# Threshold search of a sparse attention: flip words in PSUM, and the bits of the second search placed anew

**Trace summary.** One profiled execution on the slowest core, in us unless ns is written; L12 is line 12 of the kernel. 1 busy time (PEld: TensorE's weight loads), 2 busy tenths in 40 slices (PEclk: granted clock), 3 DMA queues, 4 the chain that ended last, 5 costly groups with the idle time before them and its releaser, 6 DMA issues.

```text
span 1428.3 us, 19391 instructions
## 1 busy us (share of the span) xinstructions
PE 1376.4 (96%) x7142; PEld 1125.8 (79%) x7142; DVE 1013.1 (71%) x1592; ACT 605.1 (42%) x1229; POOL 329.0 (23%) x383
## 2 busy tenths in 40 slices
PE   7999999999989889998999999999999999999998
PEld 7887888887777567777778888888887888888886
DVE  5748789998999546765877777777776765565633
ACT  6434552315823776574522222222222656453221
POOL 4545457711541475652000000000000000000000
PEclk9999999999999999999999999999999999999999
DMA  6322223225323021133234555444458866662211
GB/s 215 82 56 71 79 84 116 94 92 192 111 101 143 31 74 61 45 91 107 55 131 165 177 177 177 161 148 153 156 193 289 316 239 223 237 213 75 67 53 45
DMA packets 137150, 189.02 MB, mean 132 GB/s; under 512 B 12768, under 2 KB 75616, under 8 KB 137056
## 3 DMA queue, kind: packets, MB, share of 16 engines
q1 hardware_dynamic: 120224, 152.17, 32.5%
q10 hardware_dynamic: 16832, 35.61, 6.5%
HBM read 130.08 MB, written 57.67 MB: 131 GB/s over the span
## 4 chain that ended last, share of the span: by engine, by line
PE 79%; DVE 7%; issue 4%; ACT 4%; POOL 3%; DMA 1%; DVEq 1%; SPq 0%; ACTq 0%; POOLq 0%
PE ps L728 23%; PE ps L729 23%; PE ps L730 23%; PE ps L930 2%; PE ps L922 2%; PE ps L941 1%; PE ps L769 1%; POOL mxs L2721 1%; DMA raw<-in_w_in 1%; DVE sc L1915 1%; ACT lm L1444 1%; DVEq L1931 1%; PE ps L857 1%; PE ps L892 1%; PE ps L855 1%
## 5 line engine op out<-in xcount | busy, mean ns | idle before, releaser
L2593 POOL TENSOR_TENSOR smf<-smf,sml 128x1 f32<-128x1 f32 x16 | 9.1, 579 | 739.3 <-DVE smf L2474 625.2
L728 PE MATMUL ps<-bh,ah 128*128 128x512 f32 x308 | 120.1, 390 | 2.4 <-DVE u2b L2315 2.4
L730 PE MATMUL ps<-bh,al 128*128 128x512 f32 x308 | 119.9, 389 | 0.0
L729 PE MATMUL ps<-bl,ah 128*128 128x512 f32 x308 | 119.8, 389 | 0.0
L728 PE MATMUL ps<-wbh,xth 128*128 128x512 f32 (+1 forms) x320 | 118.9, 371 | 0.0
L729 PE MATMUL ps<-wbl,xth 128*128 128x512 f32 (+1 forms) x320 | 117.7, 368 | 0.0
L730 PE MATMUL ps<-wbh,xtl 128*128 128x512 f32 (+1 forms) x320 | 117.7, 368 | 0.0
L2421 DVE TENSOR_TENSOR al<-ra,ah 128x512 fp32r<-128x512 f32 x77 | 53.1, 690 | 70.7 <-ACT ah L1671 70.3
L728 PE MATMUL ps<-th,ssh 128*128 128x512 f32 x240 | 93.6, 390 | 1.8 <-DVE u2b L2291 1.2
L730 PE MATMUL ps<-th,ssl 128*128 128x512 f32 x240 | 93.4, 389 | 0.0
L729 PE MATMUL ps<-tl,ssh 128*128 128x512 f32 x240 | 93.4, 389 | 0.0
(11 more groups left out here) (375 smaller groups left out, 3871.1 us busy)
## 6 DMA issues: line engine op xcount, KB each, us to landing
raw<-in_w_in SPq DMA_DIRECT2D x49, 256.0 KB, 3.0
wt<-in_w_ffn_down SPq DMA_DIRECT2D x44, 256.0 KB, 7.2
down_sums<-wt ACTq DMA_DIRECT2D x44, 256.0 KB, 5.0
ra<-hidden_sums SPq DMA_DIRECT2D x44, 256.0 KB, 2.9
rb<-down_sums SPq DMA_DIRECT2D x44, 256.0 KB, 3.5
raws<-in_w_ffn_gate SPq DMA_DIRECT2D x21, 512.0 KB, 3.9
raws<-in_w_ffn_up SPq DMA_DIRECT2D x21, 512.0 KB, 5.3
ret_rows<-stg SPq DMA_DIRECT2D x32, 320.0 KB, 3.4
```

The lines of the kernel that those rows point to most:

```text
L728: pe.matmul(o, ah, wh, start=start, stop=False, skip_group_check=resumes)
L729: pe.matmul(o, ah, wl, start=False, stop=False, skip_group_check=resumes)
L730: return pe.matmul(o, al, wh, start=False, stop=stop, skip_group_check=resumes)
```

**Old kernel.**

- median of 3 runs: 1430.89 us (1429.82 to 1433.61)
- span of the profiled execution: 1428.3 us
- PE busy: 1376.4 us, 96%
- DVE busy: 1013.1 us, 71%
- ACT busy: 605.1 us, 42%
- POOL busy: 329.0 us, 23%
- chain that ended last: PE 79%, DVE 7%, issue 4%, ACT 4%, POOL 3%

**Reference program.**

```python
def block(args):
    ql_b, qi_b, wi_b, start = args
    t = start + jnp.arange(Q_BLOCK)
    rel = jax.nn.relu(jnp.einsum('bthd,bsd->bths', qi_b, ki).astype(jnp.float32))
    iscore = jnp.einsum('bths,bth->bts', rel, wi_b.astype(jnp.float32))
    causal = s_idx[None, :] <= t[:, None]
    iscore = jnp.where(causal[None], iscore, -jnp.inf)
    _, sel = lax.top_k(iscore, topk)
    valid = sel <= t[None, :, None]
    ...
# in the layer
proj = h @ w_in[i]
...
ry = retention_chunkwise(rq, rk, rv).astype(x.dtype)
ry = layer_norm(ry, ret_norm_g[i], ret_norm_b[i]).reshape(B, S, RET_WIDTH)
y_ret = jax.nn.silu(r_g) * ry
...
o_lat = dsa_sparse_attention(q_lat, c_kv, qi, ki, wi)
...
mix = jnp.concatenate([y_ret, y_dsa], axis=-1) @ w_out[i]
```

**Change tried.** The flip words of search A and of the first 21 bits of search B go to the last eight columns of PSUM bank 7, and the junk output of one `count` of search A goes from PSUM to a new SBUF tile. Of the bits of search B, 24 instead of 20 come before the retention norms, none instead of three between them, and 8 instead of 9 beside the mix. The retention writes bank 7 from its first item on, so TensorE now waits, ahead of that item, until the 21 bits with flip words in PSUM are done; a counter `v_flip` is raised by each of them. To have a name for it, two counters of ScalarE's squares become one.

```diff
--- before.py
+++ after.py
@@ -139,6 +139,7 @@
     KL = sb("kl", [P, S], 196.5, F32R)
     AC = sb("ac", [P, RT, SMALL], 200.5)
     JUNK3 = sb("junk3", [P, (B0 + 2) * P], 206.5, mybir.dt.uint8)
+    JUNK4 = sb("junk4", [P, (B0 + 3) * P], 172, mybir.dt.uint8)
     JUNKB = {b: sb(f"junkb{b}", [P, (b + 1) * P], 164 + (b - B0 - 3) * 1.25, mybir.dt.uint8) for b in range(B0 + 3, RT)}
     TIE_A, RANK_A = (sb(f"{n}_a", [P, (B0 + 3) * P], a, mybir.dt.bfloat16) for n, a in (("tie", 168), ("rank", 170)))
     JUNKM = {b: sb(f"junkm{b}", [P, (b + 1) * P], 204.5 + (b - B0 - 3), mybir.dt.uint8) for b in range(B0 + 3, RT)}
@@ -265,12 +266,13 @@
     SMF = sb("smf", [P, 64], 206.25)
 
     PS = ctx.enter_context(nc.psum_tensor("ps", [P, 8 * 512], F32))
+    FLIP_P = PS[:, 8 * 512 - 8:8 * 512 - 8 + RT - B0].bitcast(I32)
 
     def bank(i, n=512):
         return PS[:, 512 * i:512 * i + n]
 
 
-    names = """a_sq v_var p_rs v_xn t_xt a_xh v_xl v_ang a_trig a_whi v_qlo a_kh v_kl p_wlo t_unit a_ev
+    names = """v_flip v_var p_rs v_xn t_xt a_xh v_xl v_ang a_trig a_whi v_qlo a_kh v_kl p_wlo t_unit a_ev
         v_link p_link v_nrm p_nrs t_nt a_nt t_ix a_rl v_acc p_caus v_mask p_tri p_rot
         t_rb a_rb t_sc a_st p_st t_ro a_o a_silu p_zero v_lnv p_lnr v_y t_yr a_yrt
         t_lg v_lm a_ex t_tp a_tp t_pv v_rs a_bs a_rs v_ms t_vt a_vt a_mss p_mr x1_made a_fss p_fr fn_made
@@ -324,8 +326,9 @@
 
     SEARCH_A, SEARCH_B = (B0 + 1, B0 + 2), (B0 + 3, B0 + 4, B0 + 5)
     SIGN = 31
-    BITS_AHEAD, BITS_BETWEEN, BITS_MIX = 20, 3, 9
+    BITS_AHEAD, BITS_MIX = 24, 8
     PIECES = 3 * len(SEARCH_B)
+    BITS_IN_PSUM = 21
 
     PIECES_AT = {13: 1, 21: 1, 29: 1, 37: 2, 45: 2, 53: 2}
     assert sum(PIECES_AT.values()) == PIECES
@@ -415,7 +418,7 @@
     ROWS_IN_TURN = (4, 5, 6, 7, 0, 1, 2, 3)
     squares = ([("fo0", r) for r in range(4)] + [("fo1", r) for r in range(4, RT)] + [("fo0", r) for r in range(4, RT)] +
                [("fo1", r) for r in range(4)] + [("u", i) for i in range(RT + 1)])
-    sq_at = {u: n + 1 for n, u in enumerate(squares)}
+    sq_at = {u: RT + n + 1 for n, u in enumerate(squares)}
     PROLOGUE = ((0, 0), (1, 0), (0, 1), (1, 1))
 
 
@@ -814,6 +817,7 @@
                 pe.wait_ge(load_rp[hp % 2][2 * r // RT], 16 * (hp // 2 + 1))
             if n == 0:
                 pe.wait_ge(s["v_mask"], 3)
+                pe.wait_ge(s["v_flip"], BITS_IN_PSUM)
                 keep_clock(6, 6)
                 pe.wait_ge(s["a_ev"], LAST)
             if n >= 2:
@@ -1261,8 +1265,8 @@
         def square(r):
             act.wait_ge(load_x[r], 16)
             if r:
-                act.wait_ge(s["a_sq"], r)
-            sc.activation(pair(3), XN[r][:, :], ACT.Square, accum_out=cols["ss0"][:, r:r + 1]).then_inc(s["a_sq"], 1)
+                act.wait_ge(s["a_sqs"], r)
+            sc.activation(pair(3), XN[r][:, :], ACT.Square, accum_out=cols["ss0"][:, r:r + 1]).then_inc(s["a_sqs"], 1)
 
         def x_hi(r):
             act.wait_ge(s["t_xt"], r + 1)
@@ -1714,8 +1718,7 @@
 
         def square_into(use, src, col):
 
-            if sq_at[use] >= 2:
-                act.wait_ge(s["a_sqs"], sq_at[use] - 1)
+            act.wait_ge(s["a_sqs"], sq_at[use] - 1)
             junk = JK2 if src.shape[1] == 512 else JF
             sc.activation(junk[:, :], src, ACT.Square, accum_out=SMF[:, col:col + 1]).then_inc(s["a_sqs"], 1)
 
@@ -1850,7 +1853,7 @@
 
         for r in range(RT + 2):
             if r < RT:
-                dve.wait_ge(s["a_sq"], r + 1)
+                dve.wait_ge(s["a_sqs"], r + 1)
                 v.tensor_scalar(cols["v0"][:, r:r + 1], cols["ss0"][:, r:r + 1], 1.0 / D, EPS, ALU.mult, ALU.add)\
                  .then_inc(s["v_var"], 1)
             if r >= 2:
@@ -1942,26 +1945,29 @@
             return CAND[:, b - B0:b - B0 + 1].bitcast(F32)
 
         def count_junk(b):
-            return JUNK3[:, :] if b == B0 + 1 else pair(3, (b + 1) * P)
-
-        def search_step(blocks, m, junks=None):
+            return (JUNK3, JUNK4)[b - B0 - 1][:, :]
+
+        def search_step(blocks, m, junks=None, flip=FLIP):
             for b in blocks:
                 ins = count(b, 0.0 if m == SIGN else bound(b), ALU.is_ge, junks[b][:, :] if junks else count_junk(b))
             link(ins)
-            set_bit(blocks, m)
-
-        def set_bit(blocks, m):
+            ins = set_bit(blocks, m, flip)
+            if blocks is SEARCH_B and flip is FLIP_P:
+                ins.then_inc(s["v_flip"], 1)
+                dve.wait_ge(s["v_flip"], SIGN - m + 1)
+            else:
+                link(ins)
+
+        def set_bit(blocks, m, flip):
 
             i = slice(blocks[0] - B0, blocks[-1] - B0 + 1)
             if m == SIGN:
-                link(v.tensor_scalar(CAND[:, i], CNT[:, i], float(TOPK), -1.0, ALU.is_lt, ALU.mult))
-                link(v.tensor_scalar(CAND[:, i], CAND[:, i], 1 << (SIGN - 1), None, ALU.bitwise_xor))
-                return
-            link(v.tensor_scalar(FLIP[:, i], CNT[:, i], float(TOPK), float(1 << m), ALU.is_lt, ALU.mult))
+                link(v.tensor_scalar(flip[:, i], CNT[:, i], float(TOPK), -1.0, ALU.is_lt, ALU.mult))
+                return v.tensor_scalar(CAND[:, i], flip[:, i], 1 << (SIGN - 1), None, ALU.bitwise_xor)
+            link(v.tensor_scalar(flip[:, i], CNT[:, i], float(TOPK), float(1 << m), ALU.is_lt, ALU.mult))
             if m > 0:
-                link(v.scalar_tensor_tensor(CAND[:, i], CAND[:, i], 1 << (m - 1), FLIP[:, i], ALU.bitwise_xor, ALU.bitwise_xor))
-            else:
-                link(v.tensor_tensor(CAND[:, i], CAND[:, i], FLIP[:, i], ALU.bitwise_xor))
+                return v.scalar_tensor_tensor(CAND[:, i], CAND[:, i], 1 << (m - 1), flip[:, i], ALU.bitwise_xor, ALU.bitwise_xor)
+            return v.tensor_tensor(CAND[:, i], CAND[:, i], flip[:, i], ALU.bitwise_xor)
 
         def count_ties(b, tie, junk):
             c, n = CNT[:, b - B0:b - B0 + 1], (b + 1) * P
@@ -2008,17 +2014,17 @@
                 if n >= 3 * H and (j == 2 or j == 0 and g % 2 == 1):
                     if steps_a[0] == SIGN:
                         dve.wait_ge(s["p_caus"], 3)
-                    search_step(SEARCH_A, steps_a.pop(0))
+                    search_step(SEARCH_A, steps_a.pop(0), flip=FLIP_P)
         assert not early
         for m in steps_a:
-            search_step(SEARCH_A, m)
+            search_step(SEARCH_A, m, flip=FLIP_P)
         for b in SEARCH_A:
             count_ties(b, TIE_A, count_junk(b))
             rank_ties(b, TIE_A, RANK_A)
             found_mask(b, RANK_A)
         dve.wait_ge(s["p_caus"], RT - B0)
         for m in range(SIGN, SIGN - BITS_AHEAD, -1):
-            search_step(SEARCH_B, m, JUNKB)
+            search_step(SEARCH_B, m, JUNKB, FLIP_P if m > SIGN - BITS_IN_PSUM else FLIP)
 
 
         def ret_center(hp):
@@ -2067,7 +2073,6 @@
 
         for hp in range(NP - 1):
             ret_center(hp)
-            search_step(SEARCH_B, SIGN - BITS_AHEAD - hp, JUNKM)
             if hp >= 1:
                 out_weights_lo(2 * hp - 2)
                 out_weights_lo(2 * hp - 1)
```

**Predicted.** It took TensorE's wait for the 21 search bits ahead of the retention as what is new on the path: 5.5 (wait) + 0.2 (lower clock) - 1 (norms) = +4.7 us, so 1435.6 us, range 1430.8 to 1440.6.

**Effect.** Run time stayed within half a per cent, up by 0.23%.

The kernel after takes 1434.13 us (median; 1432.39 to 1436.14) against 1430.9 us before (1429.82 to 1433.61): ratio 1.0023, 95% interval 1.0012 to 1.0034. It is slower by about 3.2 us, a quarter of a per cent: a small loss, but one that the interval tells apart from no change.

The account below looks back on a forecast made before the run.

Parts of the forecast that it names:

- the wait: TensorE ahead of the retention, for 21 bits of search B ending near 337.5 us: retention starts 5.5 us late.
- the faster search: Search A sheds delay in flips, candidates and count reads: 12 to 13 us, search B starting at about 259 instead of 271.45.
- the bits taken out between the norms: VectorE in the retention: three bits of 3.7 us mostly fill waits; removal brings the last norm forward about 1 us only.
- the lower clock: TensorE at the retention's start, after the idle stretch: perhaps part of a microsecond lost, 0.2 us in the sum.
- 21 bits of 3.74 us: Search B on VectorE ahead of the retention: 21 bits last 78.5 us and end near 337.5 us.
- a third of the steps: Search A: about a third of its 31 steps lie between score sums that TensorE paces; 12 to 13 us gain taken.

**Why the prediction was right, and which term was too large.**

**The cause.** The kernel became 3.2 us slower (1430.9 to 1434.1 us, ratio 1.0023) because TensorE must now wait, ahead of the retention, until VectorE has finished the 21 search bits whose flip words lie in the PSUM bank that the retention writes. With 19 instead of 21 such bits, the last of which ended at 328.34 us and so ahead of the projection's last matmul (332.93), and all else of the change kept, the wait did not bind and the kernel took 1430.53 us, 3.6 us less and level with before (0.9995, interval 0.9986 to 1.0004). With 24 such bits it took 1445.95 us, 11.8 us more than with 21. The merged counter alone, on the kernel before, changed nothing (1430.73 us).

**The direction and the mechanism were right.** The prediction said that the wait is what is new on the path, that the faster search does not catch up with it, and that the bits taken out between the norms give back about 1 us. It gave 1435.6 us, a rise of 4.7 us where 3.2 were measured. That it came so close is luck in part: the wait was taken 2.9 us too long, while the lower clock was taken 0.5 us too small and a gain of 1 us that did not come was counted, so the errors partly cancel (5.5 + 0.2 - 1 = 4.7 predicted, 2.6 + 0.7 - 0 = 3.3 by the traces).

**The wait was the term that was too large.** The prediction took it at 5.5 us: search B starting at 259 us, 21 bits of 3.74 us, the end at 337.5 against a projection that ends at 331.9. The trace shows the start at 257.76 and the end of the 21st bit at 335.60, so 77.8 us for 21 bits. TensorE's start of the retention moved from 333.16 (19 bits) to 335.75 (21 bits), 2.6 us. The miss of about 2.9 us has three parts. Search B, the search in blocks 5 to 7, started 1.2 us earlier than taken. The 21 bits were 0.7 us shorter. And in the executions that were profiled with 21 and with 19 bits the projection ended about 1 us later than in the profile of before, since the moment at which TensorE's clock comes up in the first unit varies between executions.

The first and the third part rest on single executions. In the profile of before, the flips and candidates of search A (blocks 3 and 4) together took 14.5 us more than they take undisturbed; 12.4 of these stand in the 21 steps from 204.7 us on, behind the score sums, where each saved microsecond counts. That favours an early start of search B. (The prediction gave away a third of the steps, which would leave 10.7 of its 16 us, and yet took 12 to 13; the trace bears out the larger number and not the working.) But the kernel before with only its counter merged, in an execution with the late projection, started search B at 268.96 us instead of 271.45, so the row on which the prediction built moves by 2.5 us between executions.

**The lower clock was the term that was too small.** It was put at 0.2 us. After 2.6 us of idle time the granted clock was 0.50 for some 3 us (336.9 to 340.1), the transposes took 0.42 us each instead of 0.27, and the first output of the retention came 3.25 us later than with 19 bits (345.58 against 342.33) where its start was 2.59 later: 0.66 us.

**The norms gave back nothing rather than 1 us.** In the kernel after, VectorE waits 4.28 and 3.68 us for GpSimd's roots, and 3.21 us for the last outputs, each about as long as the 3.7 us bit that stood there. In the profile of before, the last output was in place at 400.35 us and the last norm began at 400.67, so its start could come forward by 0.3 us at most; and its scaling hangs on GpSimd's roots. With 19 bits in PSUM and the old placement (three bits between the norms) the time was 1431.04 us, with the new placement 1430.53, no difference that the runs can tell; the last norm's scaling began at 407.26 and 407.30 us. The stage runs at the pace of its 32 items, which pass through TensorE, ScalarE and GpSimd, whatever VectorE does beside them: 59.03 us from the first output to the last before the change (341.05 to 400.08), 59.06 us with 19 bits (342.33 to 401.39), 59.02 with 21 and 59.05 with 24.

**Where the expected gain of the faster search went.** Flip words in PSUM do what they can do: search A's step fell from 2.64 us on average (204.71 to 257.48 over 20 steps before; 2.50 in the execution with only the counter merged) to 1.98. What held it up can be seen in the kernel before, in the timeline of VectorE and GpSimd over one step of search A:

```profile
248.85 1.29 POOL L2599 TENSOR_TENSOR wbl<-raw,wbh 128x512 fp32r<-128x512 f32 x1
...
249.22 0.94 DVE L1960 TENSOR_SCALAR flip<-cnt 128x2 int32<-128x2 f32 x1
...
250.20 0.16 DVE L1962 SCALAR_TENSOR_TENSOR cand<-cand,flip 128x2 int32<-128x2 int32 x1
```

The flip, 0.17 us of work, ends at 250.16, right as GpSimd's operation does at 250.14. In the kernel after, the flip into PSUM runs through in the middle of the same operation of GpSimd's (from 244.51 to 245.80), and so does the candidate behind it:

```profile
244.51 1.29 POOL L2604 TENSOR_TENSOR wbl<-raw,wbh 128x512 fp32r<-128x512 f32 x1
...
245.35 0.16 DVE L1967 TENSOR_SCALAR ps<-cnt 128x2 int32<-128x2 f32 x1
245.54 0.16 DVE L1970 TENSOR_TENSOR cand<-cand,ps 128x2 int32<-128x2 int32 x1
```

The Trainium skill, "SBUF — State Buffer", section "Who interferes with whom", says that a VectorE operation of the kind of `tensor_scalar` in a 2-port mode, or with two SBUF inputs beside a GpSimd operation that reads SBUF, takes a port pair that it shares with GpSimd, and that whoever comes second is blocked until the first is done; with that rule the traces agree, at 0.94 against 0.16 us for one flip. Both kinds are in the trace of before: the flip has one input, and the candidate, with two inputs in SBUF, took up to 0.38 us in search A. With the flip word in PSUM every candidate of search A took 0.16.

All of this is time of VectorE, which was not the bottleneck. Before the change it stood idle for 5.87 us ahead of the first norm; after it, for 12.70. What was won ahead of search B went to the four bits placed there (3.7 us each) and came out as idle time ahead of and between the norms, and the only part of the change that touched TensorE's path was the wait that the PSUM bank demands. The wait also stands earlier than it must. In the kernel's text it comes ahead of six clock-keeping transposes and the first two transposes of the retention, which write banks 6 and 0; the first matmul that writes bank 7 starts 1.1 us after the first of them with 19 bits (334.27 against 333.16). With the wait placed right ahead of that matmul, about 1 us of it would be covered by these transposes, an estimate from those two rows that no run tests.

That the wait can't simply be left away is told by the Trainium skill, "PSUM — Partial Sum Buffer", section "PSUM bank collisions raise a hardware error": two engines that access one bank in the same partitions at the same time raise a hardware error, even where the columns differ. No run here shows it; a kernel without the wait was not tried.

**What to carry to other kernels.**

Before a scratch word goes to a shared PSUM bank, ask who needs the bank next: the guard becomes a wait of that engine, and the number of steps that use it should be sized by when that engine arrives there (here the projection's end: 19 bits of 3.73 us fit and 21 did not), not by how many steps profit. The 20th bit ended at 331.88 us, ahead of the projection's last matmul at 332.75 but behind the 331.64 of the profile of before, so 20 would just about fit; they were not run. Put the wait right ahead of the first instruction that writes the bank. A piece of work that fills the wait between two dependent steps is free; taking it out gives nothing back, and the idle time before the next dependent operation shows afterwards what it had filled. And a faster engine off the critical path gives nothing until some wait on the path is for it.

**What was not expected of the hardware.**

- An idle stretch of TensorE of only 2.6 us was followed by some 3 us at the lower of its two clock levels (granted clock 0.50 from 336.9 to 340.1 us, 1.00 ahead of the idle stretch): clock-keeping transposes in fours took 1.06 us and then 0.60 us again. After 13.8 us of idle time (24 bits in PSUM) the stretch at the lower level was of the same sort and the loss less than twice as large: the first output came 10.34 us after the start of the retention (357.27 less 346.93), 9.83 after the short wait (345.58 less 335.75), and 9.17 with no wait (342.33 less 333.16). A short idle stretch does not do the same in every execution: ahead of the retention's last transposes TensorE was idle for 2.25 us in the profile of before, and eight transposes then took 1.09 us at a granted clock of 1.00; with 19 bits it was idle for 2.23 us, and the same eight took 1.97, with 0.50 granted from 412.9 us on. So the 0.66 us need not be lost in every execution.
- A flip (tensor_scalar on two or three int32 words) takes 0.16 us into PSUM and 0.17 us into SBUF when nothing disturbs it, and reading the count's accumulator took 141 ns where the count wrote its junk to PSUM and 83 ns where it wrote to SBUF.
- Executions of one kernel spread over some 4 us: the kernel before took 1429.14 to 1433.61 us in 27 executions, 16 of them at 1431.7 us or less with a mean granted clock of 0.994 to 0.997 and 11 at 1431.8 or more with 0.992 or 0.993. A change of 3 us can't be judged by one execution of each, nor by one pair of profiles: the spans of before and after differ by 6.1 us, the medians by 3.2.
